# Two transformer blocks on one core: bank numbers, fillers and the split of weight pieces rearranged at seven places

## The diff under test

Seven places change. (1) Between the first block's two layers, TensorE issues three filler matmuls instead of one between the two tiles' transposes, and two instead of one behind them. (2) In the last expert pair, the three matmuls that bring kept sums into the accumulators move behind the transposes of the hidden activations. (3) The projections fq and fk use banks (0, 1) and (2, 3) instead of (1, 3) and (0, 2). (4) The second low-rank products use banks (5, 6) instead of (7, 6), and the projection mg2 right behind them writes 5, then 6. (5) The low part of the second half of the weights pa is made by GpSimd instead of VectorE. (6) ScalarE makes the high part of the first half of mg0 behind the exponentials of the softmax instead of ahead of them. (7) Between the second block's layers, VectorE makes the low part of the second half of the weights lat ahead of the last residual addition instead of behind the norm.

```diff
--- before.py
+++ after.py
@@ -69,6 +69,8 @@
 HIGHS = [sum(split == 1 for _, split in PIECES[:_u]) for _u in range(len(PIECES) + 1)]
 HIGH_USER = [_u for _u, (_, _split) in enumerate(PIECES) if _split == 1]
 POOL_LOW = [PIECE_AT["wo0a"], PIECE_AT["q1"], PIECE_AT["wo1a"], PIECE_AT["wo1a"] + 1]
+POOL_FIRST = len(POOL_LOW)
+POOL_LOW += [PIECE_AT[f"pa.{_l}"] + 1 for _l in range(DEPTH)]
 SPLITS = [sum(split > 0 for _, split in PIECES[:_u]) for _u in range(len(PIECES))]
 LOWS = [sum(PIECES[_v][1] > 0 and (_v in POOL_LOW) == (_u in POOL_LOW) for _v in range(_u)) for _u in range(len(PIECES))]
 
@@ -687,7 +689,7 @@
                     proj_T("kvk0", memT, (0, 5))
                     pe_eng.wait_ge(sem("xT_split"), 1)
                 else:
-                    transpose_tokens(x_nat, "x_first", "x_ready", 0, 1, 1, "x_half")
+                    transpose_tokens(x_nat, "x_first", "x_ready", 0, 3, 2, "x_half")
                 proj_T(f"q{i}", xT, (2, 3))
                 pe_eng.wait_ge(bank_free[0], pe.used(0))
                 pe_eng.wait_ge(bank_free[2], pe.used(2))
@@ -945,13 +947,12 @@
                     up(p)
                     if p < last:
                         gather(p + 1, 0)
-                    else:
-                        pe_eng.wait_ge(sem("put_taken"), 4 * (NPAIR - 1) * (i + 1))
-                        for n in range(3):
-                            keep(n)
                     turn(p)
                     if p < last:
                         gather(p + 1, 1)
+                    else:
+                        for n in range(3):
+                            keep(n)
                     down(p)
                 put_pair(last, True)
                 pe_eng.wait_ge(sem("spill_known"), i + 1)
@@ -1154,8 +1155,8 @@
                 mm(bank[:, NH:2 * NH], mat(C_ONES), lf[:, 0:NH], stop=False)
                 mm(bank[:, NH:2 * NH], mat(C_TRI), lf[:, NH:2 * NH], start=False, full=4)
                 scores(QK, turn_qk(QK))
-                proj(f"fq.{l}", xT, (1, 3))
-                proj(f"fk.{l}", xT, (0, 2))
+                proj(f"fq.{l}", xT, (0, 1))
+                proj(f"fk.{l}", xT, (2, 3))
                 proj(f"fv.{l}", xT, (5, 6))
                 apply(vn2[0])
                 proj_T(f"v.{l}", xT, (5, 6))
@@ -1185,7 +1186,7 @@
                 apply(vn2[1])
 
 
-                low_rank(l, 1, (7, 6))
+                low_rank(l, 1, (5, 6))
                 merge_gates(f"mg2.{l}")
                 key_sums(l, 1, 4)
                 merge_values(f"pb.{l}", 4 * l + 2)
@@ -1723,8 +1724,9 @@
                 act_eng.wait_ge(sem("shift_all"), act.next("shift_all"))
                 nc.scalar.activation(sh[0:64, 12, :], sh[0:64, 12, :], ACT.Tanh).then_inc(sem("tw_ready"), act.sends(sem("tw_ready")))
                 o_high(4 * l + 1)
+                high_to(f"pa.{l}", 2)
+                softmax()
                 high_to(f"mg0.{l}", 1)
-                softmax()
                 decays(l, 0)
                 rates(l, 0)
                 high_to(f"mg0.{l}", 3)
@@ -2521,10 +2523,10 @@
                 softmax(S_RSTD[:, 16:32], lambda: low_to(f"fq.{l}", 2))
                 low_to(f"fv.{l}", 0)
                 for tt in range(TT):
-                    copy_out(qn[:, tt, :, 0:HC], 1 + 2 * tt, v3(banks[1 + 2 * tt][:, :], NH))
+                    copy_out(qn[:, tt, :, 0:HC], tt, v3(banks[tt][:, :], NH))
                 low_to(f"fv.{l}", 2)
                 for tt in range(TT):
-                    copy_out(kn[:, tt, :, 0:HC], 2 * tt, v3(banks[2 * tt][:, :], NH))
+                    copy_out(kn[:, tt, :, 0:HC], 2 + tt, v3(banks[2 + tt][:, :], NH))
                 normalise()
                 low_to(f"v.{l}", 1)
                 dve_eng.wait_ge(dve.last, dve.value)
@@ -2557,7 +2559,7 @@
                 dve_eng.wait_ge(dve.last, dve.value)
                 v.tensor_copy(S_BIG[:, 0:1], sh[:, 12, 0:1]).then_inc(sem("shift_all"), dve.sends(sem("shift_all")))
                 turned_qk(FOXK)
-                softmax(None, lambda: low_to(f"pa.{l}", 2))
+                softmax(None)
                 low_to(f"mg0.{l}", 1)
                 decay_sums(l, 0)
                 low_to(f"mg0.{l}", 2)
@@ -2675,6 +2677,7 @@
                     v.tensor_copy(S_BIG2[:, 0:1], x_nat[:, 0, D - 1:D]).then_inc(sem("x_first"), dve.sends(sem("x_first")))
                     rms_mean(l + 1, 0)
                     rms_scale(l + 1, 0)
+                    low_to(f"lat.{l + 1}")
                 else:
                     add_out(0, 1)
                 add_out(1, 1)
@@ -2682,7 +2685,6 @@
                 v.tensor_copy(S_BIG[:, 0:1], x_nat[:, 1, D - 1:D]).then_inc(sem("x_ready"), dve.sends(sem("x_ready")))
                 if l + 1 < DEPTH:
                     rms_second(l + 1)
-                    low_to(f"lat.{l + 1}")
 
 
         @block.gpsimd
@@ -2719,6 +2721,7 @@
                 pool.dma_start(rows[:, D:NROWS], rows2[l, D:NROWS].partition_broadcast(P)).then_inc(sem("rows_loaded"), 16)
                 pool.dma_start(lora_sb, lora[l, :, :]).then_inc(sem("lora_loaded"), 16)
                 o_low(4 * l + 1)
+                weight_low(POOL_FIRST + l)
                 o_low(4 * l + 2)
                 for tt in range(TT):
                     n = TT * l + tt
```

## What the kernel has to compute

```python
def second_block(x, ...):
    for l in range(DEPTH):
        h = rmsnorm(x, norm_g[l])
        p = h @ w_in[l]
        (c_q, c_kv, k_r, gate_a, fq, fk, fv, ff, gate_b,
         shift_cols, gate_c, merge_cols) = split_cols(p, IN_SIZES)
        o_a = mla_branch(...)                       # attention, latent q and kv
        o_b = fox_branch(fq, fk, fv, ff, gate_b, ...)   # attention with forget gates
        ...
        w = exp(-0.606531 * sigmoid(w0 + tanh(wl) @ w_up))   # low rank decay
        a = sigmoid(a0 + al @ a_up)                          # low rank rate
        o_c = rwkv_branch(...)
        g_a, g_b, g_c = jnp.split(merge_cols, 3, axis=-1)
        merged = (sigmoid(g_a) * (o_a @ w_pa[l])
                  + sigmoid(g_b) * (o_b @ w_pb[l])
                  + sigmoid(g_c) * (o_c @ w_pc[l]))
        x = x + merged @ w_out[l]
```

## The kernel as it stood

| | |
|---|---|
| time, median of 3 runs | 1524.44 us (1524.35 to 1524.86) |
| the profiled execution's own time | 1524.44 us |
| its span | 1522.2 us |
| TensorE busy | 1456.9 us (96%) |
| VectorE busy | 834.7 us (55%) |
| ScalarE busy | 590.7 us (39%) |
| GpSimd busy | 53.5 us (4%) |
| mean granted TensorE clock | 0.993 |
| granted clock from 375 to 380 us | 0.50 |
| granted clock from 876 to 880 us | 0.60 |

### Profiler output for the unedited kernel

One profiled execution on the slowest core, in us unless ns is written; L12 is line 12 of the kernel. 1 busy time (PEld: TensorE's weight loads), 2 busy tenths in 40 slices (PEclk: granted clock), 3 DMA queues, 4 the chain that ended last, 5 costly groups with the idle time before them and its releaser, 6 DMA issues.

```text
span 1522.2 us, 21290 instructions
## 1 busy us (share of the span) xinstructions
PE 1456.9 (96%) x9008; PEld 1068.1 (70%) x9008; DVE 834.7 (55%) x1182; ACT 590.7 (39%) x880; POOL 53.5 (4%) x43
## 2 busy tenths in 40 slices
PE   6999999998999999998999999999999999999998
PEld 6886444543985544444897887888788887779886
DVE  4755112114654112125688785667677777757865
ACT  4552111112431111113555676434456549554442
POOL 0010000001020000000000000100000000001000
PEclk9999999998999999999999999999999999999999
DMA  9458999997569999994543443200555333350032
GB/s 372 166 177 354 422 422 422 422 423 294 194 232 376 423 422 422 422 423 161 173 139 124 139 166 123 72 1 29 175 207 172 135 123 132 103 181 1 1 102 92
DMA packets 47477, 340.28 MB, mean 224 GB/s; under 512 B 5296, under 2 KB 5296, under 8 KB 7568
## 3 DMA queue, kind: packets, MB, share of 16 engines
q1 hardware_dynamic: 45504, 328.03, 55.6%
q0 software_dynamic: 1872, 10.80, 1.8%
HBM read 337.76 MB, written 1.05 MB: 223 GB/s over the span
## 4 chain that ended last, share of the span: by engine, by line
PE 82%; DVE 8%; ACT 6%; issue 2%; DMA 1%; SPq 0%; DVEq 0%
PE bank L530 48%; PE bank L890 15%; PE bank L931 7%; PE bank L834 4%; PE bank L533 3%; ACT arena L1599 2%; DVE d_lo L1827 2%; ACT d_hi L1415 1%; PE bank L863 1%; PE bank L868 1%; ACT arena L1376 1%; DVE arena L2253 1%; DMA ring<-wsecond 1%; PE bank L873 1%; PE bank L916 0%
## 5 line engine op out<-in xcount | busy, mean ns | idle before, releaser
L1827 DVE TENSOR_TENSOR d_lo<-ring,d_hi 128x2048 fp32r<-128x2048 f32 (+2 forms) x111 | 249.2, 2254 | 97.5 <-ACT d_hi L1415 97.2
L1415 ACT ACTIVATE d_hi<-ring 128x2048 fp32r<-128x2048 f32 (+2 forms) x115 | 215.9, 1886 | 141.3 <-PE bank L530 115.7
L530 PE MATMUL bank<-arena 128*128 128x128 f32 (+10 forms) x2016 | 218.8, 277 | 14.3 <-issue 5.1
L530 PEld LDWEIGHTS bank<-arena 128*128 128x128 f32 (+6 forms) x2016 | 187.9, 173 | 38.3 <-issue 15.6
L1376 ACT ACTIVATE arena<-bank 128x512 f32<-128x512 f32 (+3 forms) x222 | 125.9, 582 | 212.1 <-PE bank L530 133.5
L530 PE MATMUL bank<-xT_hi,d_hi 128*128 128x256 f32 x592 | 167.2, 282 | 2.1 <-ACT arena L1695 1.7
L530 PE MATMUL bank<-d_hi,xT_hi 128*128 128x512 f32 (+1 forms) x400 | 159.2, 398 | 7.6 <-ACT arena L1637 4.0
L530 PE MATMUL bank<-xT_hi,d_lo 128*128 128x256 f32 x592 | 166.2, 281 | 0.0
L530 PE MATMUL bank<-xT_lo,d_hi 128*128 128x256 f32 x592 | 165.7, 280 | 0.0
L530 PE MATMUL bank<-d_hi,xT_lo 128*128 128x512 f32 (+1 forms) x400 | 158.0, 395 | 0.0
L530 PE MATMUL bank<-d_lo,xT_hi 128*128 128x512 f32 (+1 forms) x400 | 157.1, 393 | 0.0
(11 more groups left out here) (355 smaller groups left out, 2042.1 us busy)
## 6 DMA issues: line engine op xcount, KB each, us to landing
ring<-wmoe SPq DMA_DIRECT2D x84, 1024.0 KB, 16.2
ring<-wsecond SPq DMA_DIRECT2D x80, 1024.0 KB, 4.8
arena<-wmoe SPq DMA_DIRECT2D x72, 1024.0 KB, 16.5
ring<-wfirst SPq DMA_DIRECT2D x30, 1024.0 KB, 4.9
wide<-wmoe SPq DMA_DIRECT2D x24, 1024.0 KB, 19.1
xT_raw<-wmoe SPq DMA_DIRECT2D x12, 1024.0 KB, 19.2
rows<-lnrows POOLq DMA_DIRECT2D x4, 1024.0 KB, 7.3
ring<-wsecond SPq DMA_DIRECT2D x4, 848.0 KB, 10.6
```

Of the source, the lines that this page charges most:

```text
L530: mark(nc.tensor.matmul(o, lhsT, rhs, start=start, stop=stop, skip_group_check=loose), full)
L1415: nc.scalar.activation(high_of(u)[:, 0:width], raw[u % NRAW][:, 0:width], ACT.Copy).then_inc(sem("piece_high"), 1)
L1827: v.tensor_tensor(d_lo[u % NRAW][:, 0:width], raw[u % NRAW][:, 0:width], high_of(u)[:, 0:width], SUB).then_inc(sem("piece_low"), 1)
```

## On the chip

Slower: a run takes 0.53% more time than it did.

The changed kernel takes 1532.67 us (median; 1530.24 to 1537.92) where the kernel before, run beside it, takes 1524.86 us (1523.85 to 1526.87). The ratio is 1.0053 (95% interval 1.0037 to 1.0069): 8.1 us slower, 5.6 to 10.5.

The account below looks back on a forecast made before the run. TensorE, busy 96% of the span, was taken to set the end. Fillers +1.9, second block's two layers +2.1 and between its layers +0.8 summed to +4.8 us, so 1529.2 us, range 1524.3 to 1532.5.

Parts of the forecast that it names:

- The step that failed: Second block, ahead of mg0: pa split on GpSimd frees 2.29 us, mg0's 1.9 us copy moves behind; wait shrinks 0.35 us.
- mg2's wait for a bank: Second block, each layer: mg2 waits about 1.3 us for ScalarE's first four reads of the low-rank products.
- fq's bank: Second block: fq waits for bank 0 until 794.2 instead of 793.1; fk's 1.00 us weights wait leaves only 0.1 us.
- The fillers: Between the first block's layers: 2.7 us delay plus about 1 us, less about 1.8 us from the clock; net +1.9 us.
- The earlier split of the weights lat: Between second block's layers: removes a 0.51 us wait but delays turned tile and first projection 1.3 us; net +0.8 us.
- The kept sums: Moving them behind the turn trades one short wait for another: 0.
- The prediction's strongest way to a better outcome: Denser filler restores clock early; shorter wait at 876 no longer drops it (1.6 us lost per layer); time about 1524.5 us.

## Review

### Why the prediction was right in direction and too small in size

The forecast was 1529.2 us, range 1524.3 to 1532.5, slower as the likeliest. The kernel took 1532.67 us against 1524.86 us (ratio 1.0053, 1.0037 to 1.0069): slower, but just above the range.

**The main cause is the wait of TensorE ahead of the projection mg0**, which rose from 2.0 to 4.0 us in each of the second block's layers, about 4 of the 8.1 us by the trace, and 2.6 to 3.7 us by the three runs told here. What lengthened it is ScalarE's 1.9 us copy of mg0's weights, which moved behind the softmax's exponentials and so into the chain that this wait ends with. What was to pay for it is the split of the weights pa, which moved from VectorE (2.3 us) to GpSimd (4.6 us), and it paid nothing. Under GpSimd's split VectorE's negation of 128 x 8 row maxima took 2.40 us, where it takes 0.17 us otherwise, and ended with GpSimd's instruction (868.65 against 868.62 us). So the exponentials started no earlier relative to the work ahead of them. With the negation done by ScalarE, the wait was 2.0 us and the time 1529.65 us (ratio 1.0029). With the copy put back ahead of the exponentials it was 2.2 us, and the time 1530.93 us (ratio 1.0033). With the split put back on VectorE as well it was 2.0 us and the time 1530.47 us (ratio 1.0036). The split back on VectorE with the copy left behind was not run.

**The step that failed** is the one on this wait. The prediction had the offload free VectorE for 2.29 us, the copy take back 1.9 us, and the wait shrink by 0.35 us. The copy was sized well. The gain was not there: the offload took 2.3 us of work off VectorE and put 2.2 us (2.40 - 0.17 = 2.23) on the held negation. The term is +2.0 us per layer instead of -0.35, which is 4.7 us too little in the sum. The prediction took GpSimd's work to run beside VectorE's free of charge. Its readings of the kernel before left out the trace's own warning: at 80 us a subtraction of 128 x 128 elements on VectorE lasted 4.68 us (others of this size 0.28 or 0.29 us) and ended with a 4.69 us split on GpSimd.

The Trainium skill, SBUF — State Buffer, section "Who interferes with whom", says that VectorE and GpSimd share a pair of ports, that a `tensor_scalar` in its two-port form needs it and is blocked for the whole GpSimd instruction if that came first, and that `tensor_reduce` never contends. This case's trace agrees in what it shows: the `tensor_scalar` was held for 2.40 us until the split ended, and the reductions during the same 4.59 us split kept their 0.69 and 1.21 us. The ports themselves are seen in no run here.

**mg2's wait for a bank** was foreseen at 1.3 us per layer and measured at 1.32 us: the low-rank products now lie in the bank that mg2 writes first, and ScalarE needs its first four reads before it comes free. With the old bank the wait is gone, the trace gains no lateness there, and the time is 1531.40 us (ratio 1.0042, 1.0030 to 1.0054). That interval reaches the changed kernel's 1.0053, so it is the traces and not the time that show this term.

**fq's bank** was foreseen: the projection fq waits 1.10 us for a softmax head to be read from its bank, and the 1.00 us wait for weights in the projection fk behind it disappears for it, so 0.14 us at most is left in any trace, where 0.1 us was forecast.

**The fillers**, the extra matmuls between the first block's layers, were sized at +1.9 us: 2.7 us of delay for the second tile's transposes and 1 us behind them, less 1.8 us from a clock that comes back earlier. The delay came, at 2.5 us (380.52 - 377.33, less the 0.67 us that was there before). Between executions with the denser fillers this stage came out from 0.6 us faster to 1.4 us slower, depending on when the clock comes back: at about 377 us in one, at 380 us in another. In the two experiments with the old fillers it was 0.3 us faster. Over the five traces with the denser fillers the mean is 0.2 us slower, against those 0.3 us faster, so the term was too large on the whole. With the old fillers alone put back the ratio is 1.0048 (1.0031 to 1.0064), which doesn't settle its size.

**The earlier split of the weights lat** between the second block's layers was put at +0.8 us. The order came as foretold: the 0.51 us wait for the split goes, and the first projection waits 1.00 us for the turned tile. But it leaves the kernel only 0.2 to 0.3 us later than the kernel before.

**The kept sums**, moved behind the transposes of the hidden activations, were put at 0. In the last expert pair TensorE now waits 0.95 us for the hidden activations instead of 0.7 us for their transposes. Nothing of this is left behind it: in the first block's second layer the changed kernel is 2.07 us later than the kernel before ahead of it, and 2.05 us behind it. With the split, the copy, the low-rank bank and the fillers put back, these sums, fq's banks and the lat split together gave a ratio of 0.9998 (0.9989 to 1.0007).

With the measured sizes, the sum is 2 x 2.0 for mg0, 2 x 1.3 for mg2 and 0.3 for lat, 6.9 us of the 8.1 (5.6 to 10.5), with the fillers left out as unsettled. The rest lies within the interval. It is not ascribed to one place: in the changed kernel's profiled execution another 0.9 us goes with a granted clock of 0.66 between 1325 and 1330 us, and other executions have such dips at other places or none.

### What to carry to other kernels

Before work is moved from VectorE to GpSimd, look at what VectorE does between two waiting engines for as long as GpSimd's instruction lasts. Here a `tensor_scalar` of 128 x 8 elements and a `tensor_tensor` of 128 x 128 with both inputs in SBUF were held, and reductions were not. Look along the chain for small operations, not for large ones: one of 0.17 us became 2.40 us here, and the profile shows it as duration and not as a wait. The trace of the kernel before can be searched for this: an operation that lasts many times as long as others of its size, and ends with a GpSimd instruction.

Before a copy is moved behind work on the chain, price the change as if its companion gained nothing. When a product changes its bank, look at the next writer of that bank: a bank that is still to be read costs the time of the reads (1.3 us here), unless a later wait for something unmoved gives it back, as it did for fq.

### What the runs showed of the hardware that was not expected

An instruction of VectorE on 8 elements per partition was held for the whole rest of a GpSimd instruction, in both layers (it took 2.40 and 2.38 us, 2.2 us more than otherwise), while reductions of 512 and 1024 elements kept their 0.69 and 1.21 us. Not every `tensor_scalar` was held: one on a single element per partition took its usual 0.15 us at 371.26 us in the changed kernel, inside a GpSimd split that ran from 367.55 to 372.11 us.

The granted clock fell to 0.50 behind gaps of only 2.0 us on TensorE in the kernel before, and didn't behind gaps of 1.3 us ahead of mg2. Behind two gaps of 2.0 us it stayed full: in the second layer of the kernel with the negation on ScalarE, and in the first layer of the kernel with split and copy both put back. There TensorE came to its next wait sooner and stood in it for 1.94 and 1.91 us instead of 0.38 us. The first of these:

```profile
1292.76 0.47 PE L532 MATMUL bank<-d_hi,xT_hi 128*128 128x512 f32 x1 [1.94 <-ACT arena L1377]
```

So in the traces that show it, the full clock behind the first gap gained nothing. In the first of them it even moved the loss: behind the gap of 1.94 us the granted clock was 0.51 from 1294 to 1296 us, and 1.6 us of lateness arose there. The prediction's strongest way to a better outcome rested on this time, 1.6 us per layer, and in these two layers it would have come to nothing.
